# A gated product shifted by one and two rows: from a round trip through DRAM to transfers inside SBUF

**Profile.** The page is one execution under the profiler, slowest core; times in us unless marked ns, Lnnn a source line. Parts: engine busy times, 40 slices in busy tenths (PEclk is TensorE's granted clock), DMA queues, the critical chain, the costliest instruction groups (busy, mean ns, idle before and its releaser), DMA issues.

```text
span 1573.3 us, 24266 instructions
## 1 busy us (share of the span) xinstructions
PE 1493.4 (95%) x6767; PEld 671.4 (43%) x6768; DVE 679.4 (43%) x892; ACT 294.9 (19%) x564; POOL 688.3 (44%) x639
## 2 busy tenths in 40 slices
PE   7999999999967999999999999999999999999990
PEld 3556656656643444333333333333333333333330
DVE  1434445444433424444444444444444444444440
ACT  1232332332330000111111111111111111111110
POOL 2010213213222201565655656656656556566562
PEclk9999999999977999999999999999999999999995
DMA  9310110110253524998999889888899989898825
GB/s 349 133 41 20 61 47 14 61 60 17 77 222 88 128 91 164 311 302 294 302 299 352 260 282 333 233 260 254 264 301 346 320 287 303 277 290 256 272 35 116
DMA packets 72042, 319.51 MB, mean 203 GB/s; under 512 B 14935, under 2 KB 16472, under 8 KB 46532
## 3 DMA queue, kind: packets, MB, share of 16 engines
q1 hardware_dynamic: 41764, 237.52, 41.6%
q0 software_dynamic: 30240, 81.50, 21.6%
HBM read 280.11 MB, written 60.89 MB: 217 GB/s over the span
## 4 chain that ended last, share of the span: by engine, by line
PE 94%; DVE 1%; DMA 1%; issue 1%; ACT 1%; POOL 0%; DVEq 0%; SPq 0%; POOLq 0%; ACTq 0%
PE psP L636 55%; PE psW L636 30%; PE psT L789 6%; PE psW L819 1%; PE psW L687 1%; DMA wts<-in_w_in_dram 1%; PE psT L723 0%; PE psT L644 0%; PE psT L709 0%; ACT area L962 0%; POOL out_dram L627 0%; PE psW L664 0%; DMA x_dram<-area,sidx 0%; DVE area L1258 0%; DVE st_s L1223 0%
## 5 line engine op out<-in xcount | busy, mean ns | idle before, releaser
L636 PE MATMUL psP<-wts,area 128*64 (+2 forms) x1344 | 571.5, 578 | 8.3 <-DMA wts<-in_w_in_dram 4.5
L636 PE MATMUL psW<-wts,area 128*64 128x512 f32 (+2 forms) x1592 | 429.5, 596 | 7.3 <-DVE wts L1490 3.7
L636 PEld LDWEIGHTS psP<-wts,area 128*128 128x128 f32 (+1 forms) x1344 | 216.5, 166 | 307.3 <-issue 298.2
L636 PE MATMUL psP<-wts,bias 128*64 (+1 forms) x688 | 305.2, 596 | 1.3 <-DVE bias L1386 1.3
L636 PE MATMUL psP<-area 128*64 128x512 f32 x640 | 283.2, 595 | 0.0
L636 PE MATMUL psP<-area,bias 128*64 128x512 f32 x624 | 276.1, 595 | 0.0
L636 PEld LDWEIGHTS psW<-wts,area 128*64 128x64 f32 (+1 forms) x1592 | 151.6, 148 | 259.1 <-issue 254.7
L597 POOL DMA_INDIRECT out_dram<-area,sidx x79 | 120.1, 1521 | 268.0 <-ACT area L1073 137.8
L578 POOL COPY gidx<-area 128x1 int32 (+1 forms) x83 | 202.7, 2442 | 69.0 <-PE psT L789 69.0
L1482 DVE COPY area<-wts 128x4096 f32 x81 | 186.1, 2297 | 94.9 <-issue 86.9
L597 POOL DMA_INDIRECT x_dram<-area,sidx x79 | 171.5, 2171 | 25.8 <-issue 23.9
(11 more groups left out here) (205 smaller groups left out, 955.8 us busy)
## 6 DMA issues: line engine op xcount, KB each, us to landing
wts<-in_w_exp_gate_dram SPq DMA_DIRECT2D x64, 1024.0 KB, 9.5
wts<-in_w_exp_up_dram SPq DMA_DIRECT2D x64, 1024.0 KB, 12.3
wts<-in_w_exp_down_dram SPq DMA_DIRECT2D x64, 1024.0 KB, 7.3
wts<-in_w_in_dram SPq DMA_DIRECT2D x4, 2048.0 KB, 17.7
area<-in_x_dram SPq DMA_DIRECT2D x8, 512.0 KB, 3.5
wts<-in_w_out_dram SPq DMA_DIRECT2D x1, 4096.0 KB, 19.5
area<-u_dram SPq DMA_DIRECT2D x16, 256.0 KB, 2.8
xn_dram<-area POOLq DMA_DIRECT2D x8, 512.0 KB, 3.0
```

The costliest lines, as they stand in the source:

```text
L636: return nc.tensor.matmul(out_, lhsT, rhs, start=start, stop=stop)
```

**Timings so far.**

| | us |
|---|---|
| median of 3 runs (lowest, highest) | 1578.25 (1576.15, 1582.68) |
| the profiled execution's own time | 1575.08 |
| span of the profiled execution | 1573.3 |
| TensorE busy over the span | 1493.4 (95%) |
| TensorE busy from 80 to 440 us | 360 of 360 |
| VectorE busy over the span | 679.4 (43%) |
| GpSimd busy over the span | 688.3 (44%) |
| VectorE idle ahead of the convolution, until the loads of u1 and u2 landed | 42.4 in 8 waits |
| GpSimd idle ahead of the slot scatters, until the same loads | 74.1 in 4 waits |

**Reference program.**

```python
def short_conv_mixer(b_gate, c_gate, h, conv_w):
    S = h.shape[1]
    u = c_gate * h
    u_pad = jnp.pad(u, ((0, 0), (CONV_K - 1, 0), (0, 0)))
    v = conv_w[0] * u_pad[:, 0:S]
    for k in range(1, CONV_K):
        v = v + conv_w[k] * u_pad[:, k:k + S]
    return b_gate * v
...
        y_mix = jnp.concatenate([rms_norm(y_conv, conv_out_norm_w[l]),
                                 rms_norm(y_attn, attn_out_norm_w[l])], axis=-1)
        x = x + y_mix @ w_out[l]
```

**Change tried.** u1 and u2 are filled by four transfers from SBUF to SBUF. Rows 1 to 127 of u1 and 2 to 127 of u2 come from the tile's u, and the first rows come from a buffer of two rows, `zrow`, zero for the first tile. When all four have landed, the last two rows of u go into `zrow` for the next tile. The tensor in DRAM is gone, and with it the wait for the first stores ahead of tile 0. The counts that others wait for go from 32 to 64 for each tile.

```diff
-        u_dram = nc.dram_tensor("u_dram", [S + 2, DC], F32).ap()
...
-            sp.dma_start(u_dram[0:2, :], zrow[:, :]).then_inc(s_init_st, 16)
-            sp.wait_ge(s_init_st, 32)
 
             def shift_u(T):
 
                 sp.wait_ge(s_u_ready, T.t + 1)
-                sp.dma_start(u_dram[T.t * P + 2:(T.t + 1) * P + 2, :], u_sb).then_inc(s_u_st, 16)
-                sp.wait_ge(s_u_st, (T.t + 1) * 16)
                 if T.t:
                     sp.wait_ge(s_conv, T.t * 6)
-                sp.dma_start(u1, u_dram[T.t * P + 1:(T.t + 1) * P + 1, :]).then_inc(s_u_ld, 16)
-                sp.dma_start(u2, u_dram[T.t * P:(T.t + 1) * P, :]).then_inc(s_u_ld, 16)
+                    sp.wait_ge(s_u_st, T.t * 16)
+                sp.dma_start(u1[1:P, :], u_sb[0:P - 1, :]).then_inc(s_u_ld, 16)
+                sp.dma_start(u2[2:P, :], u_sb[0:P - 2, :]).then_inc(s_u_ld, 16)
+                sp.dma_start(u1[0:1, :], zrow[1:2, :]).then_inc(s_u_ld, 16)
+                sp.dma_start(u2[0:2, :], zrow[:, :]).then_inc(s_u_ld, 16)
+                sp.wait_ge(s_u_ld, (T.t + 1) * 64)
+                if T.t + 1 < NT:
+                    sp.dma_start(zrow[:, :], u_sb[P - 2:P, :]).then_inc(s_u_st, 16)
...
                 if t == 0:
-                    pool.wait_ge(s_init_st, 32)
+                    pool.wait_ge(s_init_st, 16)
                 if t + 3 < NT:
-                    pool.wait_ge(s_u_ld, 32 * (t + 4))
+                    pool.wait_ge(s_u_ld, 64 * (t + 4))
...
                 if first:
-                    act.wait_ge(s_init_st, 32)
+                    act.wait_ge(s_init_st, 16)
...
             def conv(T):
 
-                dve.wait_ge(s_u_ld, (T.t + 1) * 32)
+                dve.wait_ge(s_u_ld, (T.t + 1) * 64)
```

**Outcome.** Slower: a run takes 3.9% more time than it did.

| | before | after |
|---|---|---|
| median of 4 runs, us (lowest, highest) | 1578.43 (1576.15, 1582.68) | 1640.84 (1638.26, 1642.10) |
| after to before, 95% interval | | 1.039 (1.0364 to 1.0416) |
| span of the profiled execution | 1573.3 | 1636.5 |
| TensorE busy, mean clock over the span | 1493.4, 0.976 | 1509.6, 0.961 |

The change made the kernel 62.4 us slower. Nothing was added to the work of the compute engines. TensorE waits, and then runs for a while at half its clock.

What follows compares the result with a forecast made beforehand. TensorE was taken to set the time where the change acts. Five tiles 35, first tile 8, second about 6, start about 4 and clock 12 sum to 65 us, some perhaps taken up again: 1640 us, range 1598 to 1685.

Steps and rivals of the forecast that it cites:

- One engine for 127 rows: Shifted copy u1: if the chip deals only equal shares, all 260 KB pass one DMA engine at 22 GB/s, 12 us.
- How late the copies land: Shifted copies of u in the tile examined: they land near 247.5 instead of by 238.60, 9 us later.
- What the lateness costs: GpSimd's scatters wait for the copies and end near 258; the transpose of y starts near 259.4, 7 us late.
- five tiles: Tiles whose transpose of y starts 7 us late behind GpSimd's scatters: 35 us in all.
- the start: Start of the kernel: a loss of about 4 us.
- the first tile: First tile, with under 9 us from convolution to transpose: loses 8 us.
- the second: Second tile, without scatters: loses about 6 us through the routing behind the convolution on VectorE.
- the half clock: TensorE's clock at 0.50 after idle stretches: 2 us on each of six or seven stalls, 12 us.
- time taken up again: Whole kernel: some of the summed 65 us may be recovered; the prediction gave this no size of its own.
- The gain that was forecast as out of reach: Rows dealt over all 16 engines: copies land 3 us sooner, TensorE can't use that, time 1577 us.

**Why the prediction was right, and where its terms were off.**

**The main cause.** One of the four new transfers has 127 rows, and all of them go through one of 16 DMA engines. The trace shows a floor of 23 to 27 GB/s for some 10 us at a busy share of 0.06 to 0.07, one engine of 16, where the old 128-row transfers reached 390. With that transfer split into 126 rows and 1, all still inside SBUF, the kernel took 1584.19 us against 1584.76 of the kernel before on the same chip (ratio 0.9999, 0.999 to 1.0009). With the round trip through DRAM kept and only its load of u1 split into 127 rows and 1, it took 1652.13 us. So neither leaving DRAM nor the number of transfers costs anything that was measured. The row count accounts for the loss.

**One engine for 127 rows.** The forecast, 1640 us against 1640.84 measured, rested on a step that no row then showed: that the chip deals rows in equal shares only, and 127 is prime. It holds for the counts that were run. With the transfer split into 122 rows and 5, the 122 rows moved at 51 GB/s and a share of 0.12 to 0.13, two engines, and 122 has no divisor up to 16 but 1 and 2. The 126 rows showed a share of 0.84 to 0.89, where 14 of 16 would be 0.875. The Trainium skill, "DMA: Bandwidth & Descriptors" (Why a DMA increments its semaphore by 16 and not by 1), states the rule that way, the largest number up to 16 that divides the row count. The runs with 127, 126 and 122 rows agree with it.

**How late the copies land.** Forecast: 9 us later, from 22 GB/s for one engine. Measured: 14.5 us from the first issue to the convolution instead of 5.7, 8.8 later. The engine moved a little more, 23 to 27 GB/s.

**What the lateness costs.** The forecast let the late copies reach the transpose of y through GpSimd: its eight scatters, 10.4 us, were held back until the copies landed, and the reciprocal root for the attention output stands behind them in GpSimd's order. The forecast put the transpose 7 us late in five tiles, 35 together; TensorE's idle stretches there were 7.3, 6.7, 6.7, 6.6 and 6.6, 34 together. In the kernel as it stands that path ends last. It is not the only one, though. With the scatters no longer held back, the stretch before the transpose still was 3.13 us instead of 6.70 in one of these tiles, 3.1 to 4.3 in all five, and the output projection behind it waited up to 2.7 more for the routing on VectorE, which stands behind the same convolution. The ratio fell from 1.039 to 1.031 only. So most of the loss does not need the scatters.

**The terms that were mis-sized, and the luck in the sum.** The forecast gave the start 4 us, the first tile 8, and the second 6; the idle stretches were 2.6, 7.2 and 3.1. With the five tiles that makes 53 forecast and 46.9 measured. It gave the half clock 12 us; the trace leaves 15 for it (a lateness of 61.6 behind the tiles, less 46.9 of idle time). Too much in the tiles and too little for the clock partly cancel, so the terms add up to 65 where 61.6 was measured behind the tiles and 62.4 in all. The forecast took off another 3 us for time taken up again, and no row shows such a gain. That it came within 1 us of the measured time is luck; each of the terms itself was off by 1 to 3 us. The clock's part showed in the kernel before: it was 0.50 in a window where TensorE had just begun again after an idle stretch. In the changed kernel it is 0.50 from 284 to 288 us, behind a stretch of 6.7 us, and 1.00 again from 290.

**The gain that was forecast as out of reach.** A trip less saves time only if somebody waits for it. With the row counts put right (126 and 1) the copies land 4.8 us after the issue instead of 5.7, and the kernel is no faster. In the kernel before TensorE was busy without a gap from 80 to 440 us, so earlier copies had nothing to shorten.

**What to carry to other kernels.**

A shift by one partition inside SBUF makes a transfer of 127 rows, and 127 has no divisor from 2 to 16. Before a transfer is cut to an odd shape, look at the largest divisor of its row count up to 16, and split off the rows that spoil it: 126 and 1 cost nothing measurable here, 127 cost 62 us. In the trace, a long flat floor of GB/s at a sixteenth (or an eighth) of the usual top is the sign of one (or two) engines doing the work of all, and the busy share beside it (0.06, or 0.13) confirms it.

A wait that only orders the traffic, as the one ahead of the scatters, turns into a relay when what it waits for comes late; look at what stands behind it on its engine.

**What the runs showed of the hardware that was not expected.**

- SyncE's issue of the transfer behind the 127 rows took 4.1 us (median of 8 tiles, 11.3 in the first). With 127 rows from DRAM the issue behind them took 3.5 us (median), and at T = 3, where it took 0.54, the next one took 3.2. Behind 126 rows it was 0.55 and behind 122 rows 0.75. At T = 3 of the changed kernel it cost nothing: the last issue was over at 265.5 and the copies landed at 274. Why the issue is held was not tried.
- How much clock an idle stretch costs is not set by its length alone. With a stretch of 1.4 us ahead of them (the transfer split into 122 rows and 5) the eight transposes took 1.06 us in the timeline (1.04 without a stretch). With 6.6 us or more they took 1.94 each time. In between it differs: with the scatters not held back, stretches of 3.07, 3.13 and 3.08 us were followed by transposes of 1.94, 1.71 and 1.07 us.
- In the profiled execution of the kernel with 126 rows and 1, the sigmoid on ScalarE waited 9.2 us in 5 times behind its table load for something outside the profile's reach. The routing behind it came late, TensorE stood idle for 0.7 to 1.4 us in each of five tiles, and the transpose of y at T = 6 stands at 428.79, 4.6 us later than in the trace of the kernel before, though the copies were in time. No other trace of this study has such waits. The kernel before has no trace from that chip, where it is 6 us slower than on the first; whether it has the same waits there is open, and so is what they are for. The verdict on 126 rows and 1 rests on the times, 10 runs against 13.
